# Loading the weights of a two-block model in pieces of 1 to 4 KB instead of 16 KB

## The chip, the core and the metric

The program runs on one core of a Trainium2 chip. The metric is the device time of one execution in microseconds, the median of the runs. A core has a matrix engine (TensorE, PE in the profile, with its weight load as PEld), three other compute engines (DVE, ACT, POOL), a sequencer that here issues every transfer (SP), and 16 DMA engines that move data between the device memory (HBM) and the core's own memory, which has 128 partitions.

## The reference

Everything is float32 and the batch is one sequence of 256 tokens of width 1024. Two blocks follow each other.

```
first_block:  for layer in 0, 1:
    mod = silu(c) @ ada_w[layer] + ada_b[layer]        # 1024 x 6144, six shifts, scales and gates
    h = modulate(rms_norm(x), sh1, sc1)
    layer 0: gated linear attention and indexed sparse attention, h @ ab_w_in (3672 columns), @ ab_w_out
    layer 1: multi-scale pooling and stick-breaking attention,    h @ cd_w_in (2048 columns), @ cd_w_out
    x = x + g * swiglu(h, ffn_w1[layer], ffn_w2[layer])  # 1024 x 5632 and 2816 x 1024
second_block: 16 meta tokens ahead of the 256, L = 272
    differential attention and convolution, h @ w_in_2 (3072 columns), @ w_out_2
    expert-choice FFN: 16 experts, each takes its 34 best tokens:
        y_e = (silu(x_e @ w_gate[e]) * (x_e @ w_up[e])) @ w_down[e]   # 1024 x 2048, twice, and 2048 x 1024
    final rms_norm
```

The weights are some 570 MB, and 403 MB of them belong to the 16 experts. Each weight is used once.

## The kernel before

The weights stream through a ring of five places in the core's memory (`RING_T`, `RING` = 5). A place holds 128 partitions x 4096 floats, 16 KB in each partition, 2 MB in all. The list `LOADS` fixes which weight goes to which place in which order: 280 loads, one DMA each, all issued by SP through `sp_weight` (L2314). Ahead of each issue SP waits until the load that was in the same place five loads earlier has been used (`w.prev.left`). The consumer waits for the place's semaphore (`w.sem`, `w.n`), which a landed DMA raises by 16.

A load of a 1024 x 512 window of columns is read by the consumer as `w.v(KC, 512)`: partition p holds, for k = 0 to 7, row 128 k + p, 512 floats each. A feed-forward `up` load holds 256 gate columns and 256 up columns of the same rows (`up()`), a `dn` load two blocks of 128 rows x 1024 columns (half a place, 1 MB), a `down` load of an expert four such blocks. The host has copied every weight into exactly this order before the launch (`columns`, `rows`, `halves`), so that in HBM one load is one contiguous stretch and each partition's 16 KB lie together (8 KB for `dn`).

The work in order of time, with the loads: 0 to 240 us layer 0's mixer (`ada`, `iq`, `gqk`, `gv`, `dq`, `dk`, `dv`, `gr`, `abo`); 240 to 460 us its feed-forward (`up`, `dn`, with `ada` loads in between); 460 to 580 us layer 1's mixer; to 790 us its feed-forward; to 950 us the differential attention; to 1000 us routing and gathering; from there to 1937 us the 16 experts: for each four pairs of a gate and an up load (L1046 and L1047 are the two matmuls that read them) and four down loads (L1067, L1068). In the feed-forward ACT (L1310 for `up`, L1313 for `dn`) and DVE (L1867, L1869) read the place and split the weights into two parts for PE; DVE reads the `ada` loads (L1610, L1613), PE all others.

Of the kernel before, what the change touches and what calls it, by code (L numbers as in the profile page):

```python
# [15 lines left out]
D = 1024  # L16
KC = D // 128
# [3 lines left out]
SLOT = 4096  # L21
# [5 lines left out]
FE = 2048  # L27
# [40 lines left out]
def ffn_loads(layer, extra):  # L68
    out, extra = [("up", layer, 0), ("up", layer, 1)], list(extra)
    for i in range(1, 11):  # L70
        out.append(("dn", layer, i - 1))
        if i < 10:
            out.append(("up", layer, i + 1))
        if i % 2 and extra:
            out += [("ada", *extra.pop(0)), ("ada", *extra.pop(0))]
    return out + [("dn", layer, 10)]
# [49 lines left out]
class Use:  # L126
# [3 lines left out]
    def __init__(self, t, full, n, taken, before, done):  # L130
        self.t, self.full, self.n, self.taken, self.before, self.done = t, full, n, taken, before, done
# [55 lines left out]
class Ring:  # L187
    def __init__(self, nc):
        self.t = nc.alloc_sbuf_tensor("RING_T", [128, RING, SLOT], F32)
        self.sems = [nc.alloc_semaphore(f"weights{i}") for i in range(RING)]  # L190
        self.slots, n, there = {}, [0] * RING, [None] * RING
        for j, key in enumerate(LOADS):
            i = j % RING
            n[i] += 16
            there[i] = self.slots[key] = Slot(self.t[:, i, :], self.sems[i], n[i], there[i])

    def __getitem__(self, key):
# [25 lines left out]

def bc(ap, *shape):
    return ap.to_broadcast([128, *shape])


SEMS = [
# [1439 lines left out]
def dve_ab(nc, k):  # L1668
# [46 lines left out]
    u = P["decay"]  # L1715
    dve.wait_ge(u.taken, u.done)
    dve.tensor_tensor(v.E1, v.BT, bc(v.BT[:, :, 31:32], 8, 64), ALU.subtract).then_inc(s["decay_d"], 1)
    dve.tensor_tensor(v.E3, bc(v.BT[:, :, 63:64], 8, 64), v.BT, ALU.subtract).then_inc(s["decay_d"], 1)
    c128, s128 = bc(v.COS[:, 0:1, :], 2, T), bc(v.SIN[:, 0:1, :], 2, T)
    s64 = bc(v.SIN[:, 1:2, :], 2, T)  # L1720

# [584 lines left out]

def sp_weight(nc, k, key, src):

    w = k.ring[key]
    if w.prev is not None:
        nc.sync.wait_ge(*w.prev.left)
    nc.sync.dma_start(w.t[:, 0:src.shape[1]], src).then_inc(w.sem, 16)  # L2314


def sync_program(nc, k):
    sp, s, A, P = nc.sync, k.sem, k.A, k.banks

    def ada(layer, *tiles):  # L2320
        for i in tiles:
            sp_weight(nc, k, ("ada", layer, i), A["ada_w"][layer, i])

    def ffn(layer):
        for key in ffn_loads(layer, EXTRA[layer]):
            kind, _, i = key
            if kind == "ada":
                ada(key[1], i)
            else:
                sp_weight(nc, k, key, A["ffn_w1" if kind == "up" else "ffn_w2"][layer, i])  # L2330

    sp.dma_start(k.VC[:, :], A["vecs"]).then_inc(s["vecs"], 16)
    sp.dma_start(k.C[:, :], A["consts"]).then_inc(s["consts"], 16)
    sp.dma_start(k.X[:, :, :], A["xt"].rearrange("p (k t) -> p k t", k=KC)).then_inc(s["x"], 16)
    sp.dma_start(k.POS[:, :], A["pos"].broadcast_to([128, T])).then_inc(s["pos"], 16)
    ada(0, 0, 1, 2, 3)
    sp.dma_start(k.WS[:, :, :], A["small"].rearrange("p (k t) -> p k t", k=KC)).then_inc(s["small"], 16)
    sp.dma_start(k.GUP[:, :], A["gup"]).then_inc(s["gup"], 16)
    sp_weight(nc, k, "iq", A["ab_w_in"][0])
    sp_weight(nc, k, "gqk", A["ab_w_in"][1])  # L2340
    ada(0, 4, 5)
    sp.dma_start(k.CL[:, :], A["later"]).then_inc(s["later"], 16)
    sp_weight(nc, k, "gv", A["ab_w_in"][2])
    sp_weight(nc, k, "dq", A["ab_w_in"][3])
    sp_weight(nc, k, "dk", A["ab_w_in"][4])
    sp_weight(nc, k, "dv", A["ab_w_in"][5])
    sp_weight(nc, k, "gr", A["ab_w_in"][6])
    ada(0, 6, 7)
    for i in range(2):
        sp_weight(nc, k, ("abo", i), A["ab_w_out"][i])  # L2350
    ada(0, 8, 9)
    ffn(0)
    sp_weight(nc, k, "sq", A["cd_w_in"][0])
    ada(1, 4, 5)
    u = P["rms", "mix1"]
    sp.wait_ge(u.full, u.n)
    sp.dma_start(k.cd.PW, A["pool_w"].rearrange("g c d -> c g d")).then_inc(s["poolw"], 16)
    sp_weight(nc, k, "sk", A["cd_w_in"][1])
    sp_weight(nc, k, "su", A["cd_w_in"][2])
    ada(1, 6, 7)  # L2360
    sp_weight(nc, k, "sv", A["cd_w_in"][3])
    ada(1, 8, 9)
    for i in range(2):
        sp_weight(nc, k, ("cdo", i), A["cd_w_out"][i])
    ffn(1)
    for i, key in enumerate(("q2", "k2", "v2", "cx", "cc", "cb")):
        sp_weight(nc, k, key, A["w_in_2"][i])
    for i in range(2):
        sp_weight(nc, k, ("o2", i), A["w_out_2"][i])
    names = {"g": "w_gate_2", "u": "w_up_2"}  # L2370
    for x, i in (("g", 0), ("u", 0), ("g", 1), ("u", 1), ("g", 2)):
        sp_weight(nc, k, (x, 0, i), A[names[x]][0, i])


    u = P["rms", "ffn2"]
    sp.wait_ge(u.full, u.n)
    for x, i in (("u", 2), ("g", 3)):
        w = k.first[x, 0, i]
        sp.dma_start(w.t, A[names[x]][0, i]).then_inc(w.sem, 16)
    for i in range(3):  # L2380
        for half in range(2):
            u = P["tokens", i, half]
            sp.wait_ge(u.full, u.n)
    w = k.first["u", 0, 3]
    sp.dma_start(w.t, A["w_up_2"][0, 3]).then_inc(w.sem, 16)
    for e in range(E_N):
        if e:
            for i in range(4):
                sp_weight(nc, k, ("g", e, i), A["w_gate_2"][e, i])
                sp_weight(nc, k, ("u", e, i), A["w_up_2"][e, i])  # L2390
        for i in range(4):
            sp_weight(nc, k, ("d", e, i), A["w_down_2"][e, i])
    od = k.out.rearrange("p (k t) -> p k t", k=KC)
    for c in range(0, KC, 4):
        sp.wait_ge(s["hn"], HN["fin"] + c + 4)
        sp.dma_start(od[:, c:c + 4, :], k.H[:, c:c + 4, M:L]).then_inc(s["out"], 16)
    sp.wait_ge(s["out"], 32)


def build(nc, A, out):  # L2400
    k = Kit(nc, A, out)
    tensor_program(nc, k)
    scalar_program(nc, k)
    vector_program(nc, k)
    gpsimd_program(nc, k)
    sync_program(nc, k)
# [113 lines left out]
```

## Time and profile before

| | |
|---|---|
| median of 3 runs | 1955.8 us (1954.44 to 1957.28) |
| the profiled execution | 1954.44 us, span 1953.0 us |
| PE busy | 1716.3 us, 88% of the span |
| DVE, ACT, POOL busy | 33%, 19%, 1% |
| DMA queue of SP | 43218 packets, 575.15 MB, 71.5% of 16 engines' span |
| TensorE clock granted | 0.939 of full on average |

The profile's second part cuts the span in 40 slices of 48.8 us; a digit is the busy share in tenths. PE has 7 to 9 nearly everywhere. The DMA row has 1 to 7 in the first half and 9 in nearly all slices from 1025 us on, with 413 to 430 GB/s beside them. A packet here is one contiguous piece that one DMA engine moves, or the 4-byte semaphore write that each of the 16 engines makes at a DMA's end. A busy PE is not a PE at its peak: matmuls are pipelined and their ends are modelled.

### The profile page before, as it was taken

To read this page: it belongs to the slowest core of one execution; us is meant where nothing else is said; L and a number is where in the kernel's file an instruction comes from. 1 tells how busy PE (TensorE), PEld (TensorE's weight loads), DVE (VectorE), ACT (ScalarE), POOL (GpSimd) and SP (SyncE) were. 2 spreads that over 40 slices of the span, in tenths; PEclk is the share of its full clock that TensorE was granted. 3 is DMA by queue.
4 is the path that set the end of the run, shared out by engine and by line. 5 is a ranking of instruction groups with operands and counts; after the bars stand their busy time and mean duration, and the time that the engine had idled before them with its cause. 6 is when DMAs were issued, how large, how long until landed. Compare 5 with 4: busy or idle time off the path is not lost.

```text
span 1953.0 us, 21048 instructions
## 1 busy us (share of the span) xinstructions
PE 1716.3 (88%) x8993; PEld 1034.4 (53%) x8993; DVE 642.9 (33%) x1230; ACT 370.8 (19%) x649; POOL 28.8 (1%) x35
## 2 busy tenths in 40 slices
PE   4999889999989999999798889878888887797787
PEld 3776789997679999757532323222222222232222
DVE  6156678755657554344300100101001010010102
ACT  2112243333324333132100000000000000000001
POOL 0101000000000000100001000000000000000000
PEclk7999989999899999999879999989998899999989
DMA  9342457744554656123539989999999999999995
GB/s 393 139 184 87 191 219 289 313 175 173 220 194 149 250 185 237 43 96 120 215 133 413 428 363 390 425 429 428 426 426 427 428 422 428 427 422 428 426 424 243
DMA packets 43309, 576.48 MB, mean 295 GB/s; under 512 B 4673, under 2 KB 6482, under 8 KB 6866
## 3 DMA queue, kind: packets, MB, share of 16 engines
q1 hardware_dynamic: 43218, 575.15, 71.5%
q8 instruction: 72, 1.18, 0.2%
q14 instruction: 19, 0.16, 0.0%
HBM read 574.08 MB, written 1.05 MB: 294 GB/s over the span
## 4 chain that ended last, share of the span: by engine, by line
PE 68%; DMA 23%; DVE 6%; ACT 2%; issue 1%; SPq 0%; DVEq 0%; ACTq 0%
DMA RING_T<-in_w_up 22%; PE P L1046 17%; PE P L418 12%; PE P L1067 5%; PE P L741 4%; PE P L742 4%; PE P L743 4%; PE P L427 3%; PE P L760 2%; PE P L762 2%; PE P L761 2%; PE P L1025 2%; DVE ACC L1613 2%; PE P L1083 2%; PE P L445 1%; PE P L473 1%
## 5 line engine op out<-in xcount | busy, mean ns | idle before, releaser
L1046 PE MATMUL P<-RING_T,SCR 128*34 128x512 f32 x1008 | 485.2, 638 | 128.4 <-DMA RING_T<-in_w_up 128.3
L1047 PE MATMUL P<-RING_T,SCR 128*34 128x512 f32 x992 | 479.1, 640 | 0.0
L1046 PEld LDWEIGHTS P<-RING_T,SCR 128*34 128x34 f32 x1008 | 114.8, 119 | 446.1 <-issue 445.6
L2170 DVE TENSOR_TENSOR SCR<-P,SCR 34x512 f32<-34x512 f32 x64 | 44.3, 693 | 785.5 <-ACT SCR L1515 785.5
L1067 PE MATMUL P<-RING_T,SCR 128*34 128x512 f32 x512 | 230.5, 598 | 18.3 <-DMA RING_T<-in_w_down 18.3
L1068 PE MATMUL P<-RING_T,SCR 128*34 128x512 f32 x512 | 230.4, 598 | 0.0
L741 PE MATMUL P<-SCF 128*128 128x256 f32 x704 | 204.9, 291 | 15.6 <-DVE SCF L1890 10.9
L418 PE MATMUL P<-HWC,RING_T 128*128 128x256 f32 (+1 forms) x832 | 197.5, 396 | 7.9 <-ACT HWC L1167 4.1
L742 PE MATMUL P<-SCF 128*128 128x256 f32 x704 | 202.5, 288 | 0.0
L743 PE MATMUL P<-SCF 128*128 128x256 f32 x704 | 202.4, 287 | 0.0
L418 PEld LDWEIGHTS P<-HWC,RING_T 128*128 128x128 f32 x832 | 162.0, 196 | 40.9 <-issue 14.3
L1515 ACT ACTIVATE SCR<-P 34x512 f32<-34x512 f32 x64 | 37.8, 591 | 611.6 <-PE P L1047 611.6
L741 PEld LDWEIGHTS P<-SCF 128*128 128x128 f32 x704 | 138.1, 196 | 17.6 <-issue 11.7
L1067 PEld LDWEIGHTS P<-RING_T,SCR 128*34 128x34 f32 x512 | 53.6, 112 | 164.8 <-issue 123.9
L742 PEld LDWEIGHTS P<-SCF 128*128 128x128 f32 x704 | 138.7, 197 | 0.0
L743 PEld LDWEIGHTS P<-SCF 128*128 128x128 f32 x704 | 138.5, 197 | 0.0
L1867 DVE TENSOR_TENSOR SCF<-RING_T,SCF 128x1024 fp32r<-128x1024 f32 x88 | 106.1, 1221 | 39.9 <-ACT SCF L1310 39.9
L1047 PEld LDWEIGHTS P<-RING_T,SCR 128*34 128x34 f32 x992 | 113.2, 119 | 0.0
L1613 DVE SCALAR_TENSOR_TENSOR ACC<-RING_T,CND,ACC 128x512 f32<-128x512 f32 x164 | 111.6, 746 | 0.9
L1310 ACT ACTIVATE SCF<-RING_T 128x1024 fp32r<-128x1024 f32 x88 | 91.9, 1053 | 66.0 <-PE P L762 35.0
L760 PE MATMUL P<-SCF 128*128 128x256 f32 x352 | 100.7, 286 | 0.0
L761 PE MATMUL P<-SCF 128*128 128x256 f32 x352 | 99.6, 283 | 0.0
(246 smaller groups left out, 1793.8 us busy)
## 6 DMA issues: line engine op xcount, KB each, us to landing
RING_T<-in_w_down SPq DMA_DIRECT2D x64, 2048.0 KB, 13.2
RING_T<-in_w_gate SPq DMA_DIRECT2D x63, 2048.0 KB, 17.2
RING_T<-in_w_up SPq DMA_DIRECT2D x62, 2048.0 KB, 12.4
RING_T<-in_ada_w SPq DMA_DIRECT2D x24, 2048.0 KB, 12.3
RING_T<-in_ffn_w SPq DMA_DIRECT2D x22, 2048.0 KB, 8.5
RING_T<-in_ffn_w SPq DMA_DIRECT2D x22, 1024.0 KB, 4.9
RING_T<-in_ab_w_in SPq DMA_DIRECT2D x7, 2048.0 KB, 12.7
RING_T<-in_w_in SPq DMA_DIRECT2D x6, 2048.0 KB, 7.4
```

What stands on the lines that cost most here:

```text
L418: ins = nc.tensor.matmul(u.t[:, 0:n], wap[:, c, j * 128:(j + 1) * 128], h[:, c, :], start=c == 0, stop=c == KC - 1)
L741: pe.matmul(o, wh, v.HH[:, 0, c, :], start=c == 0, stop=False)
L742: pe.matmul(o, wh, v.HH[:, 1, c, :], start=False, stop=False)
L743: ins = pe.matmul(o, wl, v.HH[:, 0, c, :], start=False, stop=c == KC - 1)
L760: pe.matmul(o, wh, v.HR[:, f % NHD, 0, :], start=f == 0 and m % 2 == 0, stop=False, skip_group_check=True)
L761: pe.matmul(o, wh, v.HR[:, f % NHD, 1, :], start=False, stop=False, skip_group_check=True)
L1046: pe.matmul(u.t[0:CAP, :], xs, wg.v(KC, 512)[:, c, :], start=c == 0, stop=c == KC - 1)
L1047: ins = pe.matmul(u.t[64:64 + CAP, :], xs, wu.v(KC, 512)[:, c, :], start=c == 0, stop=c == KC - 1)
L1067: pe.matmul(u.t[0:CAP, :], hs, w.v(4, 1024)[:, c, 0:512], start=first, stop=end)
L1068: ins = pe.matmul(u.t[64:64 + CAP, :], hs, w.v(4, 1024)[:, c, 512:1024], start=first, stop=end)
L1613: nc.vector.scalar_tensor_tensor(out=acc, in0=src, scalar=k.CND[:, c:c + 1], in1=acc, op0=ALU.mult, op1=ALU.add).then_inc(sem, 1)
L1867: nc.vector.tensor_tensor(lo, w.up()[:, :, z, j * 128:(j + 1) * 128], hi.bitcast(F32), ALU.subtract).then_inc(k.sem["lo"], 1)
```

## The change

The host no longer reorders the weights: every weight is passed as it is given (only `np.ascontiguousarray`), and the DMAs pick their windows out of the row-major matrices. A 1024 x 512 window is now eight pieces of 2 KB for each partition (`win`), a `down` load four pieces of 4 KB, a `dn` load two of 4 KB, and an `up` load is issued as two DMAs, one for the gate half and one for the up half, each of eight 1 KB pieces for each partition. What lands in the ring, the order of the loads and all that the other engines do is the same.

```diff
         for j, key in enumerate(LOADS):
             i = j % RING
-            n[i] += 16
+            n[i] += 32 if key[0] == "up" else 16
...
+def win(src, c, n=512):
+    return src.rearrange("(k p) n -> p k n", p=128)[:, :, c:c + n]
...
-def sp_weight(nc, k, key, src):
+def sp_weight(nc, k, key, src, shape):

     w = k.ring[key]
     if w.prev is not None:
         nc.sync.wait_ge(*w.prev.left)
-    nc.sync.dma_start(w.t[:, 0:src.shape[1]], src).then_inc(w.sem, 16)
+    nc.sync.dma_start(w.v(*shape), src).then_inc(w.sem, 16)
...
+    wide, down = (KC, 512), (4, 1024)
...
-            sp_weight(nc, k, ("ada", layer, i), A["ada_w"][layer, i])
+            sp_weight(nc, k, ("ada", layer, i), win(A["ada_w"][layer], i * 512), wide)
...
+        w1 = A["ffn_w1"][layer].rearrange("(k p) (u f) -> p k u f", p=128, u=2)
+        w2 = A["ffn_w2"][layer].rearrange("(k p) n -> p k n", p=128)
         for key in ffn_loads(layer, EXTRA[layer]):
             kind, _, i = key
-            if kind == "ada":
+            if kind == "up":
+                w = k.ring[key]
+                sp.wait_ge(*w.prev.left)
+                for u in range(2):
+                    sp.dma_start(w.up()[:, :, u, :], w1[:, :, u, i * 256:(i + 1) * 256]).then_inc(w.sem, 16)
+            elif kind == "dn":
+                sp_weight(nc, k, key, w2[:, 2 * i:2 * i + 2, :], (2, 1024))
+            else:
                 ada(key[1], i)
-            else:
-                sp_weight(nc, k, key, A["ffn_w1" if kind == "up" else "ffn_w2"][layer, i])
...
     for e in range(E_N):
         if e:
             for i in range(4):
-                sp_weight(nc, k, ("g", e, i), A["w_gate_2"][e, i])
-                sp_weight(nc, k, ("u", e, i), A["w_up_2"][e, i])
+                sp_weight(nc, k, ("g", e, i), win(A["w_gate_2"][e], i * 512), wide)
+                sp_weight(nc, k, ("u", e, i), win(A["w_up_2"][e], i * 512), wide)
+        wd = A["w_down_2"][e].rearrange("(k p) n -> p k n", p=128)
         for i in range(4):
-            sp_weight(nc, k, ("d", e, i), A["w_down_2"][e, i])
+            sp_weight(nc, k, ("d", e, i), wd[:, 4 * i:4 * i + 4, :], down)
...
-        "ada_w": columns(g["ada_w"], range(0, 6 * D, 512)),
...
+        "ada_w": g["ada_w"], "ab_w_in": w, "ab_w_out": g["ab_w_out"][0], "cd_w_in": g["cd_w_in"][0],
+        "cd_w_out": g["cd_w_out"][0], "pool_w": g["pool_w"][0], "ffn_w1": g["ffn_w1"], "ffn_w2": g["ffn_w2"],
```

The other weights (`ab_w_in`, `ab_w_out`, `cd_w_in`, `cd_w_out`, `w_in_2`, `w_out_2`) are changed in the way of `ada_w`. PE, DVE, ACT and POOL keep their instructions in their order. SP's change at two places. First the start of layer 0's feed-forward, as SP issues it (`in_ffn_w1` are the `up` loads, `in_ffn_w2` the `dn` loads; the shape is the destination's), before:

```order
L2314 DMA RING_T<-in_ffn_w1 128x4096 x2
L2314 DMA RING_T<-in_ffn_w2 128x2048
L2314 DMA RING_T<-in_ffn_w1 128x4096
L2314 DMA RING_T<-in_ada_w 128x4096 x2
L2314 DMA RING_T<-in_ffn_w2 128x2048
```

and the same loads now:

```order
L2338 DMA RING_T<-in_ffn_w1 128x8x256 x4
L2318 DMA RING_T<-in_ffn_w2 128x2x1024
L2338 DMA RING_T<-in_ffn_w1 128x8x256 x2
L2318 DMA RING_T<-in_ada_w 128x8x512 x2
L2318 DMA RING_T<-in_ffn_w2 128x2x1024
```

Nothing has moved; each `up` load has become two DMAs and every load a set of shorter rows. Second the end of one expert and the start of the next on SP, before:

```order
L2314 DMA RING_T<-in_w_gate_2 128x4096
L2314 DMA RING_T<-in_w_up_2 128x4096
L2314 DMA RING_T<-in_w_down_2 128x4096 x4
L2314 DMA RING_T<-in_w_gate_2 128x4096
L2314 DMA RING_T<-in_w_up_2 128x4096
```

and now:

```order
L2318 DMA RING_T<-in_w_gate_2 128x8x512
L2318 DMA RING_T<-in_w_up_2 128x8x512
L2318 DMA RING_T<-in_w_down_2 128x4x1024 x4
L2318 DMA RING_T<-in_w_gate_2 128x8x512
L2318 DMA RING_T<-in_w_up_2 128x8x512
```

Here too the order stands; the gate and up loads come in rows of 512 floats (2 KB), the down loads in rows of 1024 (4 KB).

## Rows read from the trace of the kernel before

**Rows 1.** The page: DMA share and rate in 40 slices of the span.

```profile
DMA  9342457744554656123539989999999999999995
GB/s 393 139 184 87 191 219 289 313 175 173 220 194 149 250 185 237 43 96 120 215 133 413 428 363 390 425 429 428 426 426 427 428 422 428 427 422 428 426 424 243
```

**Rows 2.** The page: the chain that ended last, by engine.

```profile
PE 68%; DMA 23%; DVE 6%; ACT 2%; issue 1%; SPq 0%; DVEq 0%; ACTq 0%
```

**Rows 3.** Stretches: busy time of each engine, PE clock, DMA share, GB/s.

```profile
core 0: us, PE busy (x) PEld busy (x) DVE busy (x) ACT busy (x) POOL busy (x), PEclk, DMA share, GB/s
...
296.00:372.00 76.00, 76.00 (x639) 76.00 (x639) 60.43 (x90) 29.10 (x35) 0.00 (x0) 1.00 0.72 290
0.00:60.00 60.00, 32.21 (x155) 24.80 (x155) 32.21 (x59) 14.61 (x29) 0.52 (x5) 0.83 0.90 372
1016.00:1932.00 916.00, 769.29 (x3430) 242.35 (x3432) 86.50 (x187) 59.23 (x105) 7.67 (x5) 0.94 0.99 419
1121.00:1137.00 16.00, 16.00 (x77) 5.81 (x77) 4.18 (x10) 0.59 (x1) 0.00 (x0) 1.00 0.58 228
1193.00:1205.00 12.00, 12.00 (x62) 3.73 (x60) 1.99 (x4) 1.18 (x2) 0.00 (x0) 1.00 0.85 337
```

**Rows 4.** Waits over the whole span: total us, times, longest.

```profile
PE P L1046 <- DMA RING_T<-in_w_up: 128.3, 40, 6.4
...
PE P L1067 <- DMA RING_T<-in_w_down: 18.3, 14, 2.4
```

**Rows 5.** SP's waits, 1016 to 1932 us.

```profile
SPq L2314 <- PE P L1047: 609.7, 61, 18.1
SPq L2314 <- PE P L1068: 222.7, 60, 10.9
```

**Rows 6.** DMA, 1242 to 1360 us: packets; the queue's share; issues, us to landing.

```profile
DMA packets 3458, 50.35 MB, mean 427 GB/s; under 512 B 384, under 2 KB 384, under 8 KB 384
...
q1 hardware_dynamic: 3453, 50.28, 100.4%
...
RING_T<-in_w_up SPq DMA_DIRECT2D x8, 2048.0 KB, 15.3
```

**Rows 7.** DMA, 1948 to 1953 us, the output's 1 KB packets, in slices of 0.125 us.

```profile
DMA  0000000000079999999999879999999999992000
GB/s 0 0 0 0 0 0 0 0 0 0 25 262 360 377 336 336 360 328 360 360 319 336 221 238 311 352 344 344 344 360 344 336 360 352 328 320 74 0 0 0
DMA packets 1056, 1.05 MB, mean 210 GB/s; under 512 B 32, under 2 KB 1056, under 8 KB 1056
...
q1 hardware_dynamic: 1056, 1.05, 61.3%
...
out<-HWC SPq DMA_DIRECT2D x2, 512.0 KB, 3.0
```

**Rows 8.** DMA, 1016 to 1932 us: packets and the loads issued in it.

```profile
DMA packets 26366, 383.97 MB, mean 419 GB/s; under 512 B 2929, under 2 KB 2929, under 8 KB 2929
...
RING_T<-in_w_down SPq DMA_DIRECT2D x61, 2048.0 KB, 13.5
RING_T<-in_w_gate SPq DMA_DIRECT2D x60, 2048.0 KB, 17.5
RING_T<-in_w_up SPq DMA_DIRECT2D x60, 2048.0 KB, 12.4
```

**Rows 9.** SP's waits, 246 to 460 us (layer 0's feed-forward).

```profile
SPq L2314 <- DVE SCF L1867: 113.7, 11, 19.6
SPq L2314 <- DVE SCF L1869: 37.7, 9, 5.4
```

**Rows 10.** Waits of the engines in the same stretch, PE's longest on another engine.

```profile
PE P L741 <- DVE SCF L1890: 5.5, 1, 5.5
...
PE P L741 <- DVE SCF L1867: 2.2, 1, 2.2
```

**Rows 11.** Timeline: DVE at 221 us.

```profile
221.58 0.49 DVE L1610 TENSOR_SCALAR ACC<-RING_T,CND 128x512 f32<-128x512 f32 x1 [0.99 <-DMA RING_T<-in_ada_w]
```

**Rows 12.** Timeline: PE at the program's start.

```profile
15.21 1.84 PE L506 MATMUL P<-CND,RING_T 128*128 128x1 f32 x8 [15.21 <-DMA RING_T<-in_ada_w]
```

More of the change, by code:

```diff
@@ L2338, in sync_program @@
     sp.dma_start(k.GUP[:, :], A["gup"]).then_inc(s["gup"], 16)
-    sp_weight(nc, k, "iq", A["ab_w_in"][0])
-    sp_weight(nc, k, "gqk", A["ab_w_in"][1])
+    w_in = A["ab_w_in"]
+    sp_weight(nc, k, "iq", win(w_in, 3088), wide)
+    sp_weight(nc, k, "gqk", win(w_in, 0), wide)
     ada(0, 4, 5)
     sp.dma_start(k.CL[:, :], A["later"]).then_inc(s["later"], 16)
[L2343 to L2347, printed above, removed]
+    sp_weight(nc, k, "gv", win(w_in, 512), wide)
+    sp_weight(nc, k, "dq", win(w_in, 1552), wide)
+    sp_weight(nc, k, "dk", win(w_in, 2064), wide)
+    sp_weight(nc, k, "dv", win(w_in, 2576), wide)
+    sp_weight(nc, k, "gr", win(w_in, 1040), wide)
     ada(0, 6, 7)
     for i in range(2):
-        sp_weight(nc, k, ("abo", i), A["ab_w_out"][i])
+        sp_weight(nc, k, ("abo", i), win(A["ab_w_out"], i * 512), wide)
     ada(0, 8, 9)
     ffn(0)
-    sp_weight(nc, k, "sq", A["cd_w_in"][0])
+    w_in = A["cd_w_in"]
+    sp_weight(nc, k, "sq", win(w_in, 512), wide)
     ada(1, 4, 5)
@@ L2357, in sync_program @@
     sp.dma_start(k.cd.PW, A["pool_w"].rearrange("g c d -> c g d")).then_inc(s["poolw"], 16)
-    sp_weight(nc, k, "sk", A["cd_w_in"][1])
-    sp_weight(nc, k, "su", A["cd_w_in"][2])
+    sp_weight(nc, k, "sk", win(w_in, 1024), wide)
+    sp_weight(nc, k, "su", win(w_in, 0), wide)
     ada(1, 6, 7)
-    sp_weight(nc, k, "sv", A["cd_w_in"][3])
+    sp_weight(nc, k, "sv", win(w_in, 1536), wide)
     ada(1, 8, 9)
     for i in range(2):
-        sp_weight(nc, k, ("cdo", i), A["cd_w_out"][i])
+        sp_weight(nc, k, ("cdo", i), win(A["cd_w_out"], i * 512), wide)
     ffn(1)
-    for i, key in enumerate(("q2", "k2", "v2", "cx", "cc", "cb")):
-        sp_weight(nc, k, key, A["w_in_2"][i])
+    w_in = A["w_in_2"]
+    for key, c in (("q2", 0), ("k2", 512), ("v2", 1024), ("cx", 1536), ("cc", 2560), ("cb", 2048)):
+        sp_weight(nc, k, key, win(w_in, c), wide)
     for i in range(2):
-        sp_weight(nc, k, ("o2", i), A["w_out_2"][i])
+        sp_weight(nc, k, ("o2", i), win(A["w_out_2"], i * 512), wide)
     names = {"g": "w_gate_2", "u": "w_up_2"}
     for x, i in (("g", 0), ("u", 0), ("g", 1), ("u", 1), ("g", 2)):
-        sp_weight(nc, k, (x, 0, i), A[names[x]][0, i])
+        sp_weight(nc, k, (x, 0, i), win(A[names[x]][0], i * 512), wide)
     u = P["rms", "ffn2"]
@@ L2378, in sync_program @@
         w = k.first[x, 0, i]
-        sp.dma_start(w.t, A[names[x]][0, i]).then_inc(w.sem, 16)
+        sp.dma_start(w.v(*wide), win(A[names[x]][0], i * 512)).then_inc(w.sem, 16)
     for i in range(3):
@@ L2384, in sync_program @@
     w = k.first["u", 0, 3]
-    sp.dma_start(w.t, A["w_up_2"][0, 3]).then_inc(w.sem, 16)
+    sp.dma_start(w.v(*wide), win(A["w_up_2"][0], 3 * 512)).then_inc(w.sem, 16)
     for e in range(E_N):
@@ L2464, in fmajor @@
         return a.reshape(a.shape[0], KC, 128).transpose(2, 1, 0)
-    def columns(a, starts, n=512):
-        a = a.reshape(*a.shape[:-2], -1, 128, a.shape[-1])
-        return np.stack([np.moveaxis(a[..., c:c + n], -3, -2) for c in starts], -4).reshape(*a.shape[:-3], len(starts), 128, -1)
-    def rows(a, n):
-        a = a.reshape(*a.shape[:-2], -1, n, 128, a.shape[-1])
-        return np.moveaxis(a, -3, -2).reshape(*a.shape[:-4], a.shape[-4], 128, -1)
-    def halves(a):
-        a = a.reshape(2, KC, 128, 2, 11, 256)
-        return a.transpose(0, 4, 2, 1, 3, 5).reshape(2, 11, 128, SLOT)
     xt = np.concatenate([fmajor(g["meta_tokens_2"]), fmajor(g["x"][0])], 2).reshape(128, KC * L)
@@ L2500 @@
         "gup": np.concatenate([g["gla_gate_up"][0], g["gla_gate_b"]], 0),
-        "ada_w": columns(g["ada_w"], range(0, 6 * D, 512)),
-        "ab_w_in": columns(w, (3088, 0, 512, 1552, 2064, 2576, 1040)), "ab_w_out": columns(g["ab_w_out"][0], (0, 512)),
-        "cd_w_in": columns(g["cd_w_in"][0], (512, 1024, 0, 1536)), "cd_w_out": columns(g["cd_w_out"][0], (0, 512)),
-        "pool_w": g["pool_w"][0], "ffn_w1": halves(g["ffn_w1"]), "ffn_w2": rows(g["ffn_w2"], 2),
-        "w_in_2": columns(g["w_in_2"][0], (0, 512, 1024, 1536, 2560, 2048)), "w_out_2": columns(g["w_out_2"][0], (0, 512)),
-        "w_gate_2": columns(g["w_gate_2"][0], range(0, FE, 512)), "w_up_2": columns(g["w_up_2"][0], range(0, FE, 512)),
-        "w_down_2": rows(g["w_down_2"][0], 4),
+        "ada_w": g["ada_w"], "ab_w_in": w, "ab_w_out": g["ab_w_out"][0], "cd_w_in": g["cd_w_in"][0],
+        "cd_w_out": g["cd_w_out"][0], "pool_w": g["pool_w"][0], "ffn_w1": g["ffn_w1"], "ffn_w2": g["ffn_w2"],
+        "w_in_2": g["w_in_2"][0], "w_out_2": g["w_out_2"][0], "w_gate_2": g["w_gate_2"][0],
+        "w_up_2": g["w_up_2"][0], "w_down_2": g["w_down_2"][0],
     }
```

## The prediction, on record before the changed kernel ran

> **What bounds the kernel now.** I read the page's slices first, then the chain, then the second half of the span by stretches, then who waits for whom there. The slices [rows 1] cut the run in two. Up to 1025 us the DMA engines are mostly half idle; from there on they show 9 in nearly every slice at 413 to 430 GB/s. PE also shows 7 to 9 in those slices, and the chain gives it 68% against 23% for DMA [rows 2], so the page alone would name PE. The stretches settle it: over the 916 us from 1016 to 1932 the DMA share is 0.99 while PE is busy for 769 [rows 3], and it is PE that waits for landings, 128.3 us for up loads and 18.3 for down loads [rows 4]. SP in turn waits for PE to leave a place, 609.7 and 222.7 us [rows 5]. That looks like the opposite, but a load issued there takes 12 to 18 us to land [rows 8] while its own bytes need 5, so it queues behind one to three others: SP is late and the DMA engines still never run dry. In the expert stage, then, the time is the number of bytes over the rate of 16 DMA engines, except where PE is busy without a break and the DMA share falls: 0.58 for 16 us and 0.85 for 12 us [rows 3], 8.5 us of idle engines. Before 1016 us the loads have slack, with the few exceptions below.
>
> **What a packet costs.** The change moves the same bytes in more packets. From 1242 to 1360 us the queue moved 50.28 MB in 3453 packets, 384 of them the small ones of the semaphores, at 100.4% of 16 engines [rows 6]. 118 us x 16 x 1.004 = 1896 us over 3069 data packets is 618 ns for 16 KB. For short packets the trace has one clean place, the output, which leaves in 1 KB pieces: 61.3% of 16 engines over 5 us is 49.0 us, over 1024 packets 47.9 ns; its better slices run at 360 GB/s, which is 16 x 1024 / 360 = 45.5 ns [rows 7]. If a packet costs a fixed c and a part in proportion to its bytes, then 16 packets of 1 KB less one of 16 KB is 15 c: (766 - 618) / 15 = 9.9 ns by the mean, (728 - 618) / 15 = 7.4 ns by the better slices. The mean holds two starts, where engines wait for first data. I take c = 8 ns. The output is a store and the weights are loads, which the trace shows in no short packets of any number; so the range keeps 0 below (only bytes count) and an unmeasured cost of scattered reads above.
>
> **The sum, expert stage.** A 2 MB load gives each of the 16 engines 8 partitions: 8 packets of 16 KB now, 64 of 2 KB after. That is 56 x 8 ns = 0.45 us more for each gate or up load. A down load has 32 packets of 4 KB for each engine, 24 x 8 = 0.19 us more. In the stretch from 1016 us lie 120 gate and up loads and 63 downs, 60, 60 and 61 of them issued within it [rows 8]. 120 x 0.45 + 63 x 0.19 = 54 + 12 = 66 us. From it comes what the idle DMA time can take: in the two PE-bound stretches and the loads that feed them, about 12 loads can be 0.4 us later without anyone waiting, 5 us, and no more than the 8.5 us of idle. That leaves 61 us. Nothing else covers it: PE gets its slack enlarged, and after the last landing the end of the kernel (last down, combine, norm, output) is the same. The places stay five, so no more queues ahead than today, and SP's wait for PE shrinks by what the DMA takes longer.
>
> **The sum, the rest.** An ada load grows by 0.45, a dn load by 8 x 8 = 0.06, an up load by 120 x 8 = 0.96 us; the second DMA of an up load is one issue more on a queue that then waits anyway. In layer 0's feed-forward, the busiest stretch, the DMA share is 0.72 over 76 us with PE at 76 of 76 [rows 3]. Of its 22 MB (76 us at 290 GB/s) five up loads are 10 and four ada loads 8: 54.7 us of DMA work grow by 5 x 0.96 + 4 x 0.45 = 6.6 us to 61 of 76. SP waits there 113.7 and 37.7 us for DVE to leave a place [rows 9], and PE's longest waits are one of 5.5 and one of 2.2 us for DVE, none for a DMA [rows 10]. Cost nothing; without that cover it would be these 6.6 us for each layer, 13 together. Two waits on a landing are naked: DVE's for an ada load at 221 us [rows 11], and PE's for the first load [rows 12], which is read by DVE only after a chain of its own. One of them is worth 0.45 us and the other perhaps nothing; with the crowded first 60 us (share 0.90 [rows 3]) I add 1 us. Whole sum: 61 + 1 = 62 us. The profiled execution took 1954.44 us (span 1953.0 and 1.4 around it), 0.07% under the median of 1955.8. So 1954.4 + 62 = 2016, and over the median 2017 us, 3.1% slower.
>
> **Two rules against it.** For all rows show, a 1 KB packet reaches 352 to 360 GB/s where 16 KB reach 427 [rows 6, 7]. The Trainium skill (DMA: Bandwidth & Descriptors, Specifications) gives 512 bytes as the least transfer for line rate; read as a threshold it would make 1, 2 and 4 KB as good as 16 and the sum zero. The rows of the output speak against that reading. The same page (Why small descriptors are slow) speaks of a fixed 3 cycles of the DMA engine for each packet, 3.5 ns at its 850 MHz; by that the sum would be an estimated 27 us, as in rival 1 below. In the other direction the page (Latency and other measured facts) tells of rates halved when the rows of a copy lie 4 MB apart in HBM and nearly whole at 512 KB; here they lie 8 KB apart in the gate and up weights, and no row here shows such a read.
>
> **Rivals.**
> 1. *Half the cost.* The 7 to 10 ns belong to the stores, and loads pay about half: c = 1.5 to 5 ns, the sum in proportion, 1965 to 1993 us. For it: the output's slices are of a stream of 1.5 us only. Against: the bytes and the fixed part would have to overlap better for reads, and nothing in the rows says so. 12%.
> 2. *No slower.* The reads of the next piece run beside the present one, so that only bytes count, and the DMA share above 1.00 [rows 6] does hint that packets overlap a little. It decides if c for loads is under 0.5 ns: 3.9 us over the 120 x 56 + 63 x 24 = 8232 added packets of an engine. Then 1952 to 1960 us. A gain would need a rate above 427, and the slices never hold more than 430 [rows 1]. 3%, of which 1% faster.
> 3. *Reads from scattered rows are slower in themselves.* A gate or up load touches a quarter of each 8 KB row of the matrix, 1024 pieces for each load; if these ran at the 352 GB/s of the 1 KB pieces, 252 MB would take 715 instead of 589 us, and the time would be 1955 + 126 + 12 - 5 = 2088 us. If HBM gave less, there is no bound. Against it: 16 KB pieces are read at 427 GB/s from 16 places at once too. 13%, from 2045 us up.
> 4. *The queue can't be fed.* Each load now needs 1024 pieces described instead of 128. The output had 512 of them described, moved and landed in 3.0 us [rows 7], against 5.4 us for 1024 here, so the makers keep pace unless something is paid between DMAs. With 0.3 us a load that would be 183 x 0.3 = 55 us on top, 2072 us. 5%.
> 5. *The feed-forward loses its slack*, up to 13 us on top, 2030 us. 3%, inside the range.
>
> **How the numbers follow.** My forecast, c from 6 to 11 ns and so 2000 to 2043 us, has 64%; its value is 2017. The range must reach into rivals 1, 3 and 4: from 1985 to 2070 us it leaves out some 7% below and 12% above. No change is within 0.2% (3.9 us), about what a measurement of this kernel can tell. Only rival 2 lies there or below: faster 0.01, same 0.02, slower 0.97.
>
> **What would show it.** In the changed profile: the queue with some 270 thousand packets for the same 575 MB; the expert stage still at a DMA share of 0.99 or 1.00 but at 395 to 405 GB/s instead of 427, 62 to 63 us for an expert instead of 59; PE's waits for up loads well above 128 us, with its busy time unchanged; the stretch before 1016 us as long as now to 1 or 2 us, and no PE wait for a feed-forward load. I would be wrong about c if a stretch of full share gives a rate under 385 or over 415 GB/s (rivals 3 and 1), wrong about the feeding if the share falls below 0.97 while loads are queued (rival 4), and wrong about the cover if the 246 to 460 us stretch grows by more than 2 us (rival 5).

## The result and the profile after

The changed kernel takes 2030.3 us (median of 4 runs, 2022.9 to 2033.4) against 1956.5 us of the kernel before, timed beside it. The ratio is 1.0372, with a 95% interval of 1.034 to 1.0405: 74 us slower, where 62 had been forecast. The profiled execution took 2031.6 us, with a span of 2030.1 us, 77.1 more than before.

The page of the changed kernel, its DMA rows in 40 slices of 50.8 us and its queue, beside [rows 1]:

```profile
DMA  9452658747447554233399999999999999999996
GB/s 358 148 182 84 213 197 315 271 146 253 167 168 244 192 179 153 87 108 130 132 369 396 353 379 396 396 396 392 390 396 394 395 391 391 396 396 392 390 389 236
...
q1 hardware_dynamic: 270002, 575.15, 77.1%
```

The same 575.15 MB now go in 270002 packets instead of 43218. The first half shows rates much as before. From 1220 us to the last slice but one stand 389 to 396 GB/s where 422 to 429 stood. The two slices before that hold the stretches in which PE is the bound: 353 and 379 now, 363 and 390 in [rows 1].

The stretches that answer to [rows 3], with the two in which the front differs (us, busy time of PE, PEld, DVE, ACT and POOL, granted clock, DMA share, GB/s):

```profile
0.00:60.00 60.00, 31.91 (x145) 24.27 (x146) 31.88 (x58) 14.09 (x29) 0.52 (x5) 0.83 1.00 363
55.00:70.00 15.00, 15.00 (x62) 12.36 (x61) 1.38 (x2) 2.51 (x5) 0.00 (x0) 0.66 0.43 162
200.00:232.00 32.00, 26.86 (x134) 23.01 (x133) 20.90 (x42) 10.22 (x25) 0.00 (x0) 0.89 0.61 202
1016.00:2009.00 993.00, 793.90 (x3470) 248.82 (x3468) 87.12 (x188) 60.09 (x106) 7.67 (x5) 0.92 1.03 389
```

and the two of the front in the kernel before:

```profile
55.00:70.00 15.00, 15.00 (x77) 12.53 (x76) 1.38 (x2) 2.98 (x7) 0.00 (x0) 0.89 0.08 33
200.00:232.00 32.00, 27.49 (x147) 23.97 (x145) 23.64 (x42) 7.32 (x11) 0.00 (x0) 1.00 0.63 254
```

The expert stage runs at 389 GB/s over all and still at full DMA share; [rows 3] had 419. A share over 1.00 can only come about when packets of one engine overlap in time. With short packets the busy time is therefore no longer a measure of what the queue could do, and the rate is what must be read.

Who waited for whom (total us, times, longest) answers to [rows 4], and SP's waits from 1016 to 2010 us to [rows 5]:

```profile
PE P L1050 <- DMA RING_T<-in_w_up: 177.9, 49, 7.4
...
PE P L1071 <- DMA RING_T<-in_w_down: 21.1, 21, 3.1
```

```profile
SPq L2318 <- PE P L1051: 543.6, 63, 42.7
SPq L2318 <- PE P L1072: 137.4, 32, 10.9
```

PE waits 49.6 us more for up loads, and SP waits less for PE. The moments at which the loads land place the 77.1 us. The first down load lands at 1024.6 us (1016.4 before), the last one at 2008.7 (1931.6 before), and from there to the end both kernels take 21.4 us. So 68.9 us were lost between the down landings, which I call the expert stretch (984.1 us against 915.2), and 8.2 us ahead of it. The experiments settle both.

### The profile page after: what moved, and what is told of

It reads as the page before. It is cut to its first block, busy times and chain, and to the rows that moved or that the text cites. A ratio compares the mean times of both kernels' runs of the same rounds, so it can differ in the third digit from the quotient of the medians.

```text
span 2030.1 us, 21070 instructions
## 1 busy us (share of the span) xinstructions
PE 1739.1 (86%) x8993; PEld 1044.3 (51%) x8993; DVE 642.6 (32%) x1230; ACT 370.6 (18%) x649; POOL 28.8 (1%) x35
## 3 DMA queue, kind: packets, MB, share of 16 engines
q1 hardware_dynamic: 270002, 575.15, 77.1%
## 4 chain that ended last, share of the span: by engine, by line
PE 64%; DMA 27%; DVE 5%; ACT 2%; issue 1%; SPq 1%; DVEq 0%; ACTq 0%
DMA RING_T<-in_w_up 24%; PE P L1050 15%; PE P L422 13%; PE P L1071 4%; PE P L745 4%; PE P L746 4%; PE P L747 4%; PE P L431 3%; DMA RING_T<-in_w_down 2%; PE P L764 2%; PE P L766 2%; PE P L765 2%; PE P L1029 2%; PE P L449 1%; PE P L1087 1%; DVE ACC L1617 1%
## 5 line engine op out<-in xcount | busy, mean ns | idle before, releaser
L1050 PE MATMUL P<-RING_T,SCR 128*34 128x512 f32 x1008 | 498.6, 653 | 177.9 <-DMA RING_T<-in_w_up 177.9
L1051 PE MATMUL P<-RING_T,SCR 128*34 128x512 f32 x992 | 492.5, 655 | 0.0
L1050 PEld LDWEIGHTS P<-RING_T,SCR 128*34 128x34 f32 x1008 | 117.2, 121 | 505.4 <-issue 505.2
L1071 PE MATMUL P<-RING_T,SCR 128*34 128x512 f32 x512 | 233.3, 602 | 21.2 <-DMA RING_T<-in_w_down 21.1
L1072 PE MATMUL P<-RING_T,SCR 128*34 128x512 f32 x512 | 233.3, 603 | 0.0
L1071 PEld LDWEIGHTS P<-RING_T,SCR 128*34 128x34 f32 x512 | 53.5, 113 | 170.7 <-issue 127.6
L1051 PEld LDWEIGHTS P<-RING_T,SCR 128*34 128x34 f32 x992 | 115.7, 122 | 0.0
```

The lines of the kernel that those rows point to most:

```text
L1050: pe.matmul(u.t[0:CAP, :], xs, wg.v(KC, 512)[:, c, :], start=c == 0, stop=c == KC - 1)
L1051: ins = pe.matmul(u.t[64:64 + CAP, :], xs, wu.v(KC, 512)[:, c, :], start=c == 0, stop=c == KC - 1)
L1071: pe.matmul(u.t[0:CAP, :], hs, w.v(4, 1024)[:, c, 0:512], start=first, stop=end)
L1072: ins = pe.matmul(u.t[64:64 + CAP, :], hs, w.v(4, 1024)[:, c, 512:1024], start=first, stop=end)
```

## The experiments

**Which half costs.** First only the experts' weights were read raw:

```diff
+    def gu(name, e, i):
+        return win(A[name][e], i * 512)
...
-                sp_weight(nc, k, ("g", e, i), A["w_gate_2"][e, i])
...
+                sp_weight(nc, k, ("g", e, i), gu("w_gate_2", e, i))
...
-            sp_weight(nc, k, ("d", e, i), A["w_down_2"][e, i])
+            sp_weight(nc, k, ("d", e, i), wd[:, 4 * i:4 * i + 4, :])
```

> Only the experts' weights are read from the row-major matrices (gate and up in 2 KB pieces, down in 4 KB); all loads before the experts are packed as in the kernel before. In the changed kernel the stretch from the first down load's landing (1024.6 us) to the last one's (2008.7) takes 984.1 us against 915.2 before, 68.9 more, and what lies ahead of it 8.2 more. Theory A, the front's 8 us come from a lower granted clock of TensorE in a few places and not from the loads: this kernel keeps the 69 and has by chance 0 to 8 in front, 2025 to 2033 us. Theory B, the front's loads cost the 8 us: 1956 + 69 = 2025 us, with every run at least 5 us under the changed kernel's median of 2030. Rival, the experts' pieces aren't the cause: 1956 us.

Then the other half, all but the experts' weights raw, that is the changed kernel with its expert loads as before:

```diff
-                sp_weight(nc, k, ("g", e, i), win(A["w_gate_2"][e], i * 512), wide)
+                sp_weight(nc, k, ("g", e, i), A["w_gate_2"][e, i], (4096,))
```

> The other half: everything except the experts' weights is read in 1, 2 and 4 KB pieces, the experts' weights are packed. Theory A (the front's loads are covered, its 8 us were the clock's): 1957 us, at most 2 us over the kernel before in the median, with a spread between runs that holds 8 us. Theory B (the loads cost it, by SP that stands at its issues until the queue has room, 14.8 us for the first four against 2.1 before): 1963 to 1965 us, in every run.

Measured: the experts alone 2031.2 us, ratio 1.0356 (1.0326 to 1.0385), the same as the whole change within the intervals. The front alone 1956.6 us, ratio 0.9984 (0.9964 to 1.0003). The front costs nothing that can be measured, and the experts all of it. Stretches of the kernel with only the experts raw:

```profile
0.00:60.00 60.00, 31.46 (x142) 23.78 (x143) 31.57 (x58) 13.63 (x28) 0.52 (x5) 0.83 0.91 372
55.00:70.00 15.00, 15.00 (x65) 12.28 (x62) 1.38 (x2) 2.52 (x5) 0.00 (x0) 0.68 0.09 36
```

and of the kernel with only the front raw:

```profile
0.00:60.00 60.00, 32.10 (x154) 24.72 (x155) 32.13 (x59) 14.60 (x29) 0.52 (x5) 0.83 0.99 363
55.00:70.00 15.00, 15.00 (x77) 12.49 (x76) 1.38 (x2) 2.90 (x6) 0.00 (x0) 0.89 0.43 163
```

These rows should be read beside those of the kernel before and of the changed kernel for the same 15 us. From 55 to 70 us PE was busy without a break in all four, at a granted clock of 0.66 (changed) and 0.68 (experts raw) in two kernels and 0.89 (before, front raw) in the others. Each clock came once with raw and once with packed loads in front. The first down load landed at 1025.3 us with the front packed and only the experts raw, and at 1016.5 us with the front raw. All ten profiles of this case, those of the experiments below included, say the same: with the front packed that moment lies at 1016.4, 1021.3, 1022.2, 1024.9, 1024.9 and 1025.3 us, with the front raw at 1016.5, 1020.2, 1022.1 and 1024.6. The two earliest are the two kernels whose experts are packed, but no expert load is issued before 876 us, and the kernel with only the experts raw was already 4.7 us behind at 80 us, with the same loads up to there. So the 8.2 us of the front in the changed kernel's profile are not the loads'. Where most of the time was lost, near 60 and near 210 us, the changed kernel shows a lower clock than the kernel before (0.66 for 0.89, 0.89 for 1.00); that it accounts for all of the 8.2 us is not shown, and why one execution gets it and another doesn't stays open. The kernel before has such a spread itself: 13 runs in this comparison gave 1952.8 to 1965.8 us. Theory A of the two stands for the front; its sum for the experts stands too.

**Gate and up, or down.** Gate and up raw, down packed:

> Only gate and up weights of the experts are read in 2 KB pieces, down and all else packed. In the changed kernel gate and up loads follow each other at 5.42 us against 4.90, 0.52 us for 56 packets more in each engine, 9.3 ns each. Cost per packet: 120 x 0.52 = 62 us less some 6 that PE-bound stretches take, 2012 us; the down loads' share would then be the remaining 13 us of the experts. If the down loads' 4 KB pieces cost nothing, this kernel takes as long as the one with all experts' weights raw, 2025 us.

2017.4 us, ratio 1.0291 (1.0259 to 1.0324), some 5 us over the time expected. Its expert stretch is 969.2 us, 54.0 more than before, and its first down load lands 4.9 us later than before, though all its loads up to 870 us are packed. The down loads thus carry the other 13.7 us (982.9 with all experts' weights raw). In this kernel gate and up loads land 5.42 us apart (median) and down loads 4.90; with 4 KB pieces, in the changed kernel, the down loads land 5.12 apart.

**Short, or scattered.** The pieces stay 2 KB, but the host lays each load out as one contiguous stretch:

```diff
+    def pieces(a, n):
+        return np.moveaxis(a.reshape(*a.shape[:-1], -1, n), -2, -3)
...
-        "w_gate_2": columns(g["w_gate_2"][0], range(0, FE, 512)),
+        "w_gate_2": pieces(columns(g["w_gate_2"][0], range(0, FE, 512)), 512),
...
+    def gu(name, e, i):
+        return A[name][e, i].rearrange("j p n -> p j n")
```

> Gate and up loads in 2 KB pieces again, but the host lays each load out as one contiguous 2 MB stretch of HBM (8 blocks of 128 rows of 512 floats, so that neighbouring partitions' pieces follow each other and one partition's lie 256 KB apart); down and all else packed. Theory, a packet costs about 9 ns wherever it is read: as the kernel with only gate and up raw, 2012 us, within 0.3%. Rival, the 2 KB pieces are slow because they lie 8 KB apart and a load touches a quarter of each row of the matrix: 1956 us if that is all of it, 1970 to 2000 if a part.

2019.2 us, ratio 1.0291 (1.026 to 1.0323), which is the ratio of the kernel that reads the matrices as they are; the expert stretch is 972.4 us against 969.2. (In that kernel the pieces of neighbouring partitions lie 8 KB apart and the eight pieces of one partition 1 MB apart.) The two kernels from 1300 to 1900 us, first with the row-major matrices, then with the contiguous loads:

```profile
1300.00:1900.00 600.00, 467.70 (x2034) 146.65 (x2036) 52.23 (x115) 33.58 (x57) 0.00 (x0) 0.90 1.04 398
```

```profile
1300.00:1900.00 600.00, 470.43 (x2036) 146.96 (x2034) 51.23 (x113) 33.66 (x57) 0.00 (x0) 0.90 1.04 398
```

398 GB/s in both. Between these two layouts it doesn't matter where the pieces lie; their length does.

**The law.** The same contiguous layout with pieces of 4 KB and of 1 KB (`pieces(..., 1024)` and `pieces(..., 256)`):

> Gate and up loads in 4 KB pieces out of one contiguous 2 MB stretch each (4 blocks of 128 rows of 1024 floats), all else packed. If each packet costs a fixed 9.3 ns beside its bytes: 24 packets more for each engine and load, 0.22 us, 120 loads 27 us, of which PE-bound stretches take some 5: the stretch from the first to the last landing of a down load 937 us (915 before, 969 and 972 with 2 KB pieces), the time about 22 us over the kernel before. If instead there is a threshold between 2 and 4 KB under which packets are slow: 915 to 920 us.

> The same with 1 KB pieces, 2048 for each load. Fixed cost per packet: 120 packets more for each engine and load x 9.3 ns = 1.12 us, 120 loads 134 us less the 8 us of idle DMA time: 1041 us for the stretch of the down landings, about 2085 us in all. Rival, the queue can't be fed as pieces double (a floor in describing them, or a cost that grows): over 1060 us, and the DMA share under 1.0 in it while loads are queued.

With 4 KB 1986.3 us, ratio 1.0146 (1.0121 to 1.0171), expert stretch 938.8 us (937 expected). With 1 KB 2085.6 us, ratio 1.0654 (1.0625 to 1.0682), expert stretch 1036.6 us (1041 expected, and over 1060 if the queue couldn't be fed). To read the cost of a packet one needs a stretch in which only gate and up loads are under way. The changed kernel from 1310 to 1344 us, 2 KB pieces (packets, MB, mean rate; then the queue's packets, MB, share):

```profile
DMA packets 6510, 13.15 MB, mean 387 GB/s; under 512 B 96, under 2 KB 96, under 8 KB 6509
...
q1 hardware_dynamic: 6509, 13.13, 104.9%
```

4 KB pieces, from 1357 to 1390 us of that kernel:

```profile
DMA packets 3395, 13.51 MB, mean 409 GB/s; under 512 B 100, under 2 KB 100, under 8 KB 3394
...
q1 hardware_dynamic: 3394, 13.49, 102.4%
```

1 KB pieces, from 1316 to 1357 us of that kernel:

```profile
DMA packets 14046, 14.28 MB, mean 348 GB/s; under 512 B 112, under 2 KB 14045, under 8 KB 14045
...
q1 hardware_dynamic: 14045, 14.27, 108.9%
```

From the rates, 16 engines x 16 KB take 614 ns at 427 GB/s [rows 6], 641 at 409, 677 at 387 and 753 at 348. The differences over the added packets are 27 / 3 = 9.0, 63 / 7 = 9.1 and 139 / 15 = 9.3 ns. So one packet costs 9.0 to 9.3 ns beside its bytes, at 1, 2, 4 and 16 KB alike. There is no threshold in that range, and no sign that describing 2048 pieces for a load is slower than moving them. (The page of the 1 KB kernel puts 2% of its chain on SP's issues, but its expert stretch came out 4 us under the sum of the packets, so they added nothing.) The landings say the same: 4.89, 5.12, 5.42 and 6.02 us from one gate or up load to the next with 8, 32, 64 and 128 packets in each engine. The share of 108.9% shows why it must not be used for this: 16 x 41 x 1.089 / 13933 data packets would be 51.3 ns for a packet that in truth takes 47.1 of its engine.

**Longer pieces from the unchanged matrices.** If only the length counts, another choice of which rows go to which partition should give time back without any work of the host. For the down loads, partition p takes rows 512 i + 4 p to 4 p + 3, 16 KB together; PE turns the hidden values with a step of 4 to match:

```diff
-            ins = pe.transpose(u.t[:, j * CAP:(j + 1) * CAP], v.HT[0:CAP, i % 2, j * 128:(j + 1) * 128], ident[0:CAP, 0:CAP])
+            ins = pe.transpose(u.t[:, j * CAP:(j + 1) * CAP], ht[:, j, :], ident[0:CAP, 0:CAP])
...
-        wd = A["w_down_2"][e].rearrange("(k p) n -> p k n", p=128)
+        wd = A["w_down_2"][e].rearrange("(i p k) n -> i p (k n)", i=4, k=4)
```

Here `ht` is `v.HT[0:CAP, i % 2, :]` seen as `t (p j) -> t j p` with j = 4.

> The changed kernel, everything still read from the row-major matrices, but partition p of a down load takes four neighbouring rows of w_down (512 i + 4 p + c instead of 512 i + 128 c + p), which are 16 KB together in HBM; PE turns the hidden values with a step of 4 so that they match. 24 packets less for each engine and down load. Packet cost: 63 x 0.22 = 14 us less, the stretch of the down landings 969 to 970 us instead of 984, 2016 us in all, the same as the kernel with only gate and up in 2 KB pieces. If turning with a step of 4 costs PE something, it doesn't show, since the DMA engines set the time there. Rival, 4 KB pieces are free and the down loads had no part: 2030 us.

2017.8 us, ratio 1.0309 (1.0284 to 1.0335), expert stretch 971.3 us. The gain of 12.5 us over the changed kernel's median is the down loads' part, 14 us by the sum. Then also the gate and up loads as 512 rows x 1024 columns, so that a piece is 4 KB; PE collects two column blocks in two banks over two loads:

```diff
+def quarter(src, i):
+    a, c = 4 * (i % 2), 1024 * (i // 2)
+    return src.rearrange("(k p) n -> p k n", p=128)[:, a:a + 4, c:c + 1024]
...
+        for b in range(2):
+            u = P["egu", e, m + b]
+            for c in range(4):
+                a = 4 * h + c
...
+                pe.matmul(u.t[0:CAP, :], xs, wg.v(4, 1024)[:, c, cs], start=a == 0, stop=a == KC - 1)
```

> Everything still read from the row-major matrices. A gate or up load is now 512 rows x 1024 columns (4 KB pieces) instead of 1024 rows x 512 columns; PE collects two column blocks in two banks over two loads, with the same matmuls in another order. Down loads take four neighbouring rows for each partition, 16 KB pieces. Packet cost: gate and up loads at 5.12 us and down loads at 4.90 as in the kernels that showed them, the stretch of the down landings 939 us, the time 1982 to 1988 us, some 45 us under the changed kernel and still 27 over the kernel before, since 4 KB pieces keep 24 packets more than 16 KB ones. Rival, reading quarter rows out of a row-major matrix has a price of its own that the packed 4 KB pieces didn't show: 1990 us or more. Rival, the new order of PE's work (results of two blocks come together, and combining waits for both) becomes the bound in part: DMA share under 1.0 between 1300 and 1900 us.

1982.8 us, ratio 1.0119 (1.0086 to 1.0152), expert stretch 939.2 us (939 expected). It is 47 us faster than the changed kernel with the same inputs in HBM, and still 24 us slower than the kernel before. From 1300 to 1900 us:

```profile
1300.00:1900.00 600.00, 491.56 (x2150) 162.01 (x2152) 54.52 (x120) 34.24 (x58) 0.00 (x0) 0.93 1.02 415
```

415 GB/s, as with the packed 4 KB pieces, whose row for the same stretch is

```profile
1300.00:1900.00 600.00, 486.10 (x2134) 152.19 (x2136) 54.50 (x120) 34.29 (x58) 0.00 (x0) 0.91 1.02 415
```

so neither the row-major source nor PE's new order shows a price of its own. No version here beats the kernel before. By the law it still pays 8 x 9.2 = 74 ns a load for its packets, an estimated 14 us over the 183 loads of the expert stretch, of which only pieces over 16 KB could save a part. That wasn't tried.

## Why the prediction was right, and where it was off

- **What bounds the kernel.** Right. The expert stage's time is bytes and packets over 16 DMA engines; changing only its loads gives the whole loss, changing only the others gives none. PE's larger share on the page and in the chain was no sign of a bound; the stretches and the waits were.
- **What a packet costs.** The mechanism was right, a fixed time beside the bytes, and it is the term that was too small: I took 8 ns between 7.4 and 9.9, and the runs show 9.0 to 9.3. I had leaned to the low end because the output's mean holds two starts; the better slices were the wrong thing to favour, since single slices of 0.125 us scatter by a few packets. The upper end was no clean measure either: it was read from a busy share, and for the 1 KB loads the same reading gives 51.3 ns where a packet takes 47.1. That the two ends enclose the loads' 9.0 to 9.3 ns is in part luck; what held is that a store of 1 KB pieces showed the kind and the size of the cost.
- **The expert stage.** Forecast 54 + 12 - 5 = 61 us, measured 68.9. With the measured steps it is 120 x 0.53 + 63 x 0.23 = 64 + 14 = 78, so some 9 us were taken up, more than the 5 I gave and about all of the 8.5 us of idle DMA time. Most of it is where I had put it, in the first three experts, which hold the two PE-bound stretches. From the first down landing of the first expert to that of the fourth it took 190.1 us before, where 36 loads at 4.89 would take 176; now it takes 198.9, where 36 loads at the new steps would take 191.5. The excess fell from 14 to 7 us. The two errors partly cancel.
- **The rest.** 1 us was forecast, the profile shows 8.2, and that step missed as a reading of one execution. The kernel with only the front raw puts the loads' part at -3 us with an interval from -7 to +1, so the sum is not refuted there, and the 1 us is too small to be seen. What I had left out is that single executions of one kernel differ by some 13 us (1952.8 to 1965.8), while the three runs I had seen lay within 3. The forecast should have carried that beside its own term.
- **Feed-forward cover.** Right. The first up load is first read at 246.4 us before and 251.7 after, the last dn load at 436.3 and 441.5: nothing was lost in between, though the least time between a landing and its use fell from 6.5 to 4.5 us. No engine waited for a DMA there.
- **What would show it.** Packets (270 thousand) as said. The rate of 389 and 390 to 396 GB/s lies just under the 395 to 405 that I had named, as 9 ns instead of 8 makes it. An expert took 63.8 us (median), not 62 to 63; my own sum, 8 x 0.45 + 4 x 0.19 = 4.4 us on top of 59, should have been written as 63.4. PE's busy time, which I had said would not change, rose from 1716.3 to 1739.1 us. In the expert stage it went from 769 to 794 us while the granted clock went from 0.94 to 0.92; it had room there, so the time doesn't show it. The share was 1.03 instead of 0.99 or 1.00: I hadn't foreseen that overlapping packets count twice in it.
- **Rivals.** Half the cost and no cost are out by the law of four lengths. The rows show 1 KB pieces at 348 GB/s and 2 KB pieces at 387, so the Trainium skill's 512 bytes for line rate (DMA: Bandwidth & Descriptors, Specifications) must not be read as a length from which all are equal; and its fixed 3 cycles for a packet (same page, Why small descriptors are slow), an estimated 3.5 ns, is under half of the 9 ns measured here, and the measured figure is the one to use. Scattered reads are out by the contiguous 2 KB loads; rows 8 KB apart showed nothing of the loss that the page (Latency and other measured facts) tells of rows megabytes apart. The unfed queue is out at 1 KB, where pieces are described at 1.8 times the rate (13933 in 41 us against 6413 in 34).

## What to carry to other kernels

Where the DMA engines are the bound, count packets as well as bytes: 16 engines, each about 9 ns for a contiguous piece beside 38 ns for each KB, give 427 GB/s with pieces of 16 KB, 409 with 4, 387 with 2 and 348 with 1. Before repacking weights on the host, choose which rows go to which partition so that a partition's rows lie together, and tiles that are wide rather than deep; that gave back 47 of the 74 us here. Where transfers have slack, as in the feed-forward here with 4.5 us at the least, the length of pieces costs nothing that can be measured, even at 1 KB.

## What the runs showed of the hardware that I had not expected

SP itself is held up when loads have many pieces. The issues of the first four weight loads and the next one on SP (start, us), before:

```profile
2.59 2.08 SPq L2314 DMA_DIRECT2D RING_T<-in_ada_w  x4
4.71 0.55 SPq L2337 DMA_DIRECT2D HWC<-in_small  x1
```

and after:

```profile
2.60 14.81 SPq L2318 DMA_DIRECT2D RING_T<-in_ada_w  x4
17.46 3.76 SPq L2349 DMA_DIRECT2D HWC<-in_small  x1
```

The same five issues took 2.7 us before and take 18.6 now; the longest of the four ada issues went from 0.6 to 6.5 us. In the expert stage the gate loads' issues had a median of 328 ns before and 3730 ns after. My reading, which no run tests, is that the queue takes a limited number of pieces and the sequencer waits in the issue for room. SP has nothing else to do here, the DMA engines stayed at full share and the experts' time follows from the packets alone, so it cost nothing. What it would cost on an engine that also computes, no run here shows.
